# A decoder layer on 8 cores: own rows as the last key block, an earlier load of x_mine, norm 1 in five pieces

### What is the reference?

```python
proj = x @ w_in
q, k, v, qi, ki, wi, gate_b, gate_c, h = split(proj)      # q, k, v, qi: 8 heads x 64; ki: 64; wi: 8
q, k, qi, ki = rope(q), rope(k), rope(qi), rope(ki)
score = sum_h wi[h] * relu(qi[h] @ ki.T / 8)              # causal, top 256 keys of each row
attn = softmax(q @ k[top256].T / 8) @ v[top256]
conv = gate_b * causal_conv3(gate_c * h)
mixed = concat(rms_norm(attn), rms_norm(conv)) * gain
x = layer_norm(alpha * x + mixed @ w_out)                 # norm 1
gate, up = split(x @ w_gate_up)                           # 2 x 2816
x = layer_norm(alpha * x + (silu(gate) * up) @ w_down)    # norm 2
```

### What was edited?

Each core now gets the row blocks in its own order, its own block last; the rope tables and the causal mask follow that order. `own` and its rope table go, and qi, q and b use block 7. The padding before and after qi goes. x_mine is loaded behind v's weights, with no wait for b, and scaled later on ScalarE. Norm 1 has pieces of 1, 1, 2, 2 and 2 blocks of 128 columns, all turned before the first product; its padding is 36 transposes in front of the turns and 8 behind them; GpSimd waits for z1 before it makes its next low part.

```diff
+X1_GROUPS = [(0, 1), (1, 2), (2, 4), (4, 6), (6, 8)]
-WARM_START, WARM_NORM, WARM_QI = 44, 24, 8
+WARM_START, WARM_NORM, WARM_X1 = 44, 36, 8
-    names += [("x", b) for b in range(3, NB)] + [("own", 0)] + [("qi", i) for i in range(4)]
+    names += [("x", b) for b in range(3, NB)] + [("qi", i) for i in range(4)]
+OWN_BLOCK = NB - 1
...
+            b = OWN_BLOCK if name in ("qi", "q") else int(name[1])
+            cos, sin = cos_all[:, b, :], sin_all[:, b, :]
...
@@ sync
-            sp.dma_start(rope_mine[:], rope_own).then_inc(rope_loaded, 16)
...
-            for c in range(AT["q", 2], AT["wo", 4]):
+            for c in range(AT["q", 2], AT["b", 0]):
                 load(c)
-            sp.wait_ge(proj_ready, UNIT["b"] + 1)
             sp.dma_start(x_mine[:], x_rows).then_inc(mine_loaded, 16)
-            for c in range(AT["wo", 4], AT["c", 2]):
+            for c in range(AT["b", 0], AT["c", 2]):
                 load(c)
@@ tensor
-                    low_made(pe, AT["own", 0] if b is None else AT["x", b])
+                    low_made(pe, AT["x", OWN_BLOCK if b is None else b])
...
                 if i == 0:
-                    pe.wait_ge(proj_out, UNIT["qi"] + 1)
-                    keep_clock(WARM_QI, 6)
                     pe.wait_ge(t_free, TURN["qi"] + 1)
                     pe.wait_ge(ki_low, 1)
+                    pe.wait_ge(proj_out, UNIT["qi"] + 1)
...
-            keep_clock(WARM_QI, 6)
             project("qi")
...
-            def turn_z1(p):
-                pe.wait_ge(z1_ready, p + 1)
-                for c in range(2):
-                    t = pe.transpose(ps[:, p, c * P:(c + 1) * P], z1[:, p * PW + c * P:p * PW + (c + 1) * P], ident[:])
+            def turn_z1(g):
+                pe.wait_ge(z1_ready, g + 1)
+                first, last = X1_GROUPS[g]
+                for k in range(first, last):
+                    t = pe.transpose(z1_turn(g)[:, k - first, :], z1[:, k * P:(k + 1) * P], ident[:])
                 t.then_inc(z1_turned, 1)
...
-                    if j == 0 and k % 2 == 0:
-                        for p in range(2) if k == 0 else range(k // 2 + 1, min(k // 2 + 2, PIECES)):
-                            turn_z1(p)
-                        pe.wait_ge(x1_low, k // 2 + 1)
+                    if j == 0:
+                        if k == 0:
+                            for g in range(len(X1_GROUPS)):
+                                turn_z1(g)
+                            keep_clock(WARM_X1, 6)
+                        pe.wait_ge(x1_low, 1 + [k < last for _, last in X1_GROUPS].index(True))
@@ scalar
             copy_out("b")
-            act.wait_ge(mine_loaded, 16)
-            act.activation(x_mine[:], x_mine[:], ACT.Copy, scale=ALPHA).then_inc(mine_scaled, 1)
             highs(AT["c", 0])
...
             copy_out("v6")
             copy_out("v7")
+            act.wait_ge(mine_loaded, 16)
+            act.activation(x_mine[:], x_mine[:], ACT.Copy, scale=ALPHA).then_inc(mine_scaled, 1)
...
-            for p in range(PIECES):
-                act.wait_ge(z1_turned, p + 1)
-                for k in (2 * p, 2 * p + 1):
...
+            for g, (first, last) in enumerate(X1_GROUPS):
+                act.wait_ge(z1_turned, g + 1)
+                for k in range(first, last):
...
@@ gpsimd
             root(rstd[:, 0:1], var_eps[:, 0:1]).then_inc(root_ready, 1)
+            pool.wait_ge(z1_ready, len(X1_GROUPS))
             lows(FIRST_GU + POOL_GU)
@@ vector
-            for p in range(PIECES):
-                n = slice(p * PW, (p + 1) * PW)
+            for first, last in X1_GROUPS:
+                n = slice(first * P, last * P)
                 dve.tensor_scalar(z1[:, n], y[:, n], mv[:, 0:1], rstd[:, 0:1], ALU.subtract, ALU.mult).then_inc(z1_ready, 1)
-            for p in range(PIECES):
-                x1_lower(p)
+            for g in range(len(X1_GROUPS)):
+                x1_lower(g)
```

More of the change, by code:

```diff
@@ L96 @@
 FIRST = [c for c in SPLIT if NAMES[c][0] == "k" or NAMES[c] in (("x", 0), ("x", 1))]
-IN_RING = [c for c in SPLIT if NAMES[c][0] not in ("x", "own", "ki") and NAMES[c] not in (("qi", 0), ("qi", 1))]
-WEIGHTS = [c for c, (kind, _) in enumerate(NAMES) if kind not in ("x", "own", "ki", "qi")]
+IN_RING = [c for c in SPLIT if NAMES[c][0] not in ("x", "ki") and NAMES[c] not in (("qi", 0), ("qi", 1))]
+WEIGHTS = [c for c, (kind, _) in enumerate(NAMES) if kind not in ("x", "ki", "qi")]
 W_ROW = {c: n for n, c in enumerate(WEIGHTS)}
@@ L104 @@
 EARLY = {("k", 3): 0, ("x", 1): 1, ("x", 2): 2, ("ki", 0): 3, ("x", 3): 4, ("x", 4): 5, ("x", 5): 0, ("x", 6): 1,
-         ("x", 7): 2, ("own", 0): 3}
+         ("x", 7): 2}
+OWN_BLOCK = NB - 1
 def ring_slots():
@@ L211, in rope_tables, with build @@
     return np.cos(angle).astype(np.float32), np.sin(angle).astype(np.float32)
-def build(nc, wstream, wki, wqi, xs, own_x, conv_in, x_rows, rope_turned, rope_all, rope_own, causal, params, norms, out):
+def build(nc, wstream, wki, wqi, xs, conv_in, x_rows, rope_turned, rope_all, causal, params, norms, out):
     ctx = ExitStack()
@@ L241, in build @@
         x_lo = at("x_lo", X + 32 * KB, [P, NB, KT, P], F32R)
-        own_hi = at("own_hi", OW, [P, KT, P], F32R)
-        own_lo = at("own_lo", OW + 4 * KB, [P, KT, P], F32R)
         w_hi = [at(f"w_hi{n}", W + RINGB * n, [P, QI_CHUNK], F32R) for n in range(RING)]
@@ L275, in build @@
         sin_all = at("sin_all", REST + 512 + KB, [P, NB, 32], F32)
-        rope_mine = at("rope_mine", REST + 512 + 2 * KB, [P, 2, 32], F32)
         small = at("small", REST + 768 + 2 * KB, [P, 142], F32)
@@ L385, in raw_of @@
             t = raw[RAW_SLOT[c]]
-            if kind in ("x", "own"):
+            if kind == "x":
                 return t[:, 0:CHUNK].rearrange("p (k s) -> p k s", k=KT)
@@ L396, in parts @@
                 return x_hi[:, i], x_lo[:, i]
-            if kind == "own":
-                return own_hi[:], own_lo[:]
             if kind == "ki":
@@ L469, in gate_bank, with z1_turn @@
             return 4 + (j + 2) % 3
+        def z1_turn(g):
+            return ps[:, g, 0:PW].rearrange("p (k s) -> p k s", s=P)
         def x1_rows(half):
@@ L526, in load @@
                     low_made(sp, RAW_BEFORE[c])
-                if kind == "own":
-                    src = own_x
-                elif kind == "x":
+                if kind == "x":
                     src = xs[i]
@@ L568, in _ @@
                 load(c)
-            sp.wait_ge(z1_turned, PIECES)
+            sp.wait_ge(z1_turned, len(X1_GROUPS))
             for n in range(2):
@@ L585, in rows_of @@
                 return x_hi[:, b, k, :], x_lo[:, b, k, :]
-            def mine(k):
-                return own_hi[:, k, :], own_lo[:, k, :]
             def first_made(c, first):
@@ L619, in project @@
                     hi, lo = (part[:, k % 2 * width:(k % 2 + 1) * width] for part in parts(c))
-                    rows = mine(k) if b is None else rows_of(b, k)
+                    rows = rows_of(OWN_BLOCK if b is None else b, k)
                     for i, (row, part) in enumerate(((rows[0], hi), (rows[0], lo), (rows[1], hi))):
@@ L1066, in _ @@
             highs(FIRST_GU + 6)
-            for p in range(PIECES):
-                act.wait_ge(z1_turned, p + 1)
-                for k in (2 * p, 2 * p + 1):
-                    act.activation(x1_turn[:, k, :], ps[:, p, (k - 2 * p) * P:(k - 2 * p + 1) * P], ACT.Identity,
+            for g, (first, last) in enumerate(X1_GROUPS):
+                act.wait_ge(z1_turned, g + 1)
+                for k in range(first, last):
+                    act.activation(x1_turn[:, k, :], z1_turn(g)[:, k - first, :], ACT.Identity,
                                    scale=norm1[:, k:k + 1], bias=norm1[:, KT + k:KT + k + 1]).then_inc(x1_made, 1)
-                act.wait_ge(x1_made, 2 * p + 2)
-                act.activation(x1_hi[:, 2 * p:2 * p + 2, :], x1_turn[:, 2 * p:2 * p + 2, :], ACT.Copy).then_inc(x1_high, 1)
+                act.wait_ge(x1_made, last)
+                act.activation(x1_hi[:, first:last, :], x1_turn[:, first:last, :], ACT.Copy).then_inc(x1_high, 1)
             def scale_x1():
@@ L1143, in rotate @@
                 pool.wait_ge(rotated, ROTATED[name] + 1)
-            pool.wait_ge(rope_loaded, 48)
+            pool.wait_ge(rope_loaded, 32)
             rotate("k0")
@@ L1378, in scaled, with x1_lower @@
                                          ALU.mult, ALU.add).then_inc(finished, 1)
[L1380 to L1383, removed]
+            def x1_lower(g):
+                cut = slice(*X1_GROUPS[g])
+                dve.wait_ge(x1_high, g + 1)
+                dve.tensor_tensor(x1_lo[:, cut, :], x1_turn[:, cut, :], x1_hi[:, cut, :].bitcast(F32), ALU.subtract
+                                  ).then_inc(x1_low, 1)
             for i, n in enumerate(ENDS):
@@ L1462 @@
     cos, sin = rope_tables()
-    rope_turned = np.stack([np.concatenate([cos.T, cos.T]), np.concatenate([sin.T, -sin.T])])
```

(11 more changed lines are left out.)

### What did one profiled run look like?

How to read it: one execution, slowest core, us unless ns; L and a number is a source line. 1 busy time by engine, 2 the same in 40 slices (tenths; PEclk the granted TensorE clock), 3 DMA queues, 4 the chain that set the end, 5 groups by cost and what they waited for, 6 DMA issues and landing times.

```text
span 316.4 us, 4412 instructions; the slowest of 8 cores (309.0 to 316.4 us)
## 1 busy us (share of the span) xinstructions
PE 297.3 (94%) x1628; PEld 252.1 (80%) x1628; DVE 244.2 (77%) x364; ACT 175.5 (55%) x253; POOL 104.1 (33%) x89
## 2 busy tenths in 40 slices
PE   8699999999999999979999999959999999999990
PEld 8578997768878888858998998847888888888880
DVE  0667886699999999969925547745998898889946
ACT  2666655775554041270148667337977777777720
POOL 1060029975099960050139918810000000000001
PEclk9999999999999999989999999968999999999996
DMA  6999925008900000896175398961999999999301
GB/s 178 251 301 310 274 90 183 19 3 204 325 5 0 0 2 1 239 308 252 52 270 210 120 311 266 316 254 32 317 288 331 329 349 339 314 315 371 139 0 66
DMA packets 18037, 62.77 MB, mean 198 GB/s; under 512 B 2400, under 2 KB 2656, under 8 KB 18016
## 3 DMA queue, kind: packets, MB, share of 16 engines
q1 hardware_dynamic: 18016, 62.49, 61.1%
HBM read 61.96 MB, written 0.52 MB: 198 GB/s over the span
## 4 chain that ended last, share of the span: by engine, by line
PE 75%; DMA 7%; DVE 6%; ACT 3%; POOL 3%; issue 3%; SPq 1%; DVEq 0%; POOLq 0%; ACTq 0%
PE banks L630 21%; PE banks L580 11%; PE banks L582 11%; PE banks L581 11%; DMA raw<-wstream 5%; PE banks L685 5%; PE banks L778 4%; DMA raw_b<-xs 2%; PE banks L768 2%; PE banks L627 2%; PE banks L701 1%; PE banks L705 1%; DVE scores L1250 1%; PE banks L755 1%; PE banks L655 1%
## 5 line engine op out<-in xcount | busy, mean ns | idle before, releaser
L444 ACT ACTIVATE w_hi<-raw 128x1024 fp32r<-128x1024 f32 (+2 forms) x55 | 54.3, 1028 | 7.8 <-DMA raw<-wqi 2.8
L630 PE MATMUL banks<-w_hi,x_hi 128*128 128x512 f32 x128 | 51.6, 403 | 4.8 <-ACT v L926 2.3
L630 PE MATMUL banks<-w_hi,x_lo 128*128 128x512 f32 x128 | 51.8, 405 | 0.0
L630 PE MATMUL banks<-w_lo,x_hi 128*128 128x512 f32 x128 | 51.0, 399 | 0.0
L453 DVE TENSOR_TENSOR w_lo<-raw,w_hi 128x1024 fp32r<-128x1024 f32 (+2 forms) x40 | 47.1, 1211 | 5.0 <-ACT w_hi L444 4.7
L453 POOL TENSOR_TENSOR w_lo<-raw,w_hi 128x1024 fp32r<-128x1024 f32 x15 | 36.6, 2463 | 20.1 <-ACT w_hi L444 20.0
L1263 DVE TENSOR_SCALAR_CACHE_REDUCE mask<-scores,small 128x1024 bf16<-128x1024 f32 x31 | 39.6, 1278 | 1.0
L1131 POOL TENSOR_TENSOR small<-small 128x1 f32<-128x1 f32 x4 | 3.6, 905 | 111.4 <-DVE small L1359 105.7
L580 PE MATMUL banks<-w_hi,x_hi 128*128 128x512 f32 x88 | 37.0, 420 | 1.9 <-DVE x_lo L1382 1.9
L582 PE MATMUL banks<-w_hi,x_lo 128*128 128x512 f32 x88 | 35.6, 405 | 0.0
L581 PE MATMUL banks<-w_lo,x_hi 128*128 128x512 f32 x88 | 35.5, 403 | 0.0
(11 more groups left out here) (184 smaller groups left out, 618.0 us busy)
## 6 DMA issues: line engine op xcount, KB each, us to landing
raw<-wstream SPq DMA_DIRECT2D x61, 512.0 KB, 9.9
raw_b<-wstream SPq DMA_DIRECT2D x21, 512.0 KB, 9.5
raw_s<-wstream SPq DMA_DIRECT2D x16, 512.0 KB, 10.6
raw_b<-xs SPq DMA_DIRECT2D x5, 512.0 KB, 7.1
raw<-wqi SPq DMA_DIRECT2D x4, 520.0 KB, 10.5
raw_s<-xs SPq DMA_DIRECT2D x2, 512.0 KB, 10.0
gains<-norms SPq DMA_DIRECT2D x2, 512.0 KB, 15.6
conv_x<-conv_in SPq DMA_DIRECT2D x1, 520.0 KB, 11.0
```

What stands on the lines that cost most here:

```text
L444: act.activation(high, whole, ACT.Copy).then_inc(w_high, 1)
L630: mm = pe.matmul(dst, row, part, start=first, stop=last)
```

### How long did it take before?

| | |
|---|---|
| time, median of 3 runs | 316.09 us (315.03 to 326.98) |
| profiled execution: its own time | 318.15 us |
| profiled execution: span of the slowest core, core 3 | 316.4 us |
| spans of cores 0 to 7 | 309.0, 315.1, 309.6, 316.4, 315.3, 310.4, 309.4, 314.2 us |
| mean granted clock of cores 0 to 7 | 0.991, 0.975, 0.990, 0.976, 0.975, 0.985, 0.991, 0.980 |
| busy on core 3: TensorE, VectorE, ScalarE, GpSimd | 94%, 77%, 55%, 33% |
| chain that ended last | TensorE 75%, DMA 7%, VectorE 6%, ScalarE 3%, GpSimd 3%, issue 3% |
| longest waits of TensorE | projection behind ScalarE's copy of v 2.3 us; norm 1: z1 2.0 us, x1's low part 1.9 us (two waits, the longer 1.5 us) |
| DMA, 222 to 308 us | 85% of the 16 engines, 282 GB/s |

### What was predicted before the run?

TensorE was taken to bound the kernel, 94% busy on core 3; savings of 1.3 + 2.3 + 1.7 + 5 = 10.3 us there and 4.5 us on core 0 put both near 305 us; forecast 306.0 us, range 302.5 to 310.5.

### Faster or slower?

The kernel now needs 1.4% more time.

| | before | changed |
|---|---|---|
| time, median | 316.15 us (4 runs) | 328.97 us (319.8 to 337.3, 4 runs) |
| ratio of comparable runs | | 1.0141, interval 1.0082 to 1.0200: slower by 1.4%, within 2% |
| slowest core of the profiled execution | 316.4 us | 318.0 us |

The ratio rests on the changed kernel's runs of 319.8 and 320.65 us, in which both dies are about equally long; it leaves out those of 337.3 us. All four runs have pairs of cores at a lowered clock, and this is the finding, so it is kept in view from here on: of 16 pairs (cores 0 and 1, 2 and 3, and so on), 12 have a mean granted clock under 0.96. In each of the two runs of 337.3 us one pair is at 0.836, the other cut pairs of all four runs are at 0.920 to 0.934.

A forecast was written before the change was run, and what follows sets the result against it.

The forecast's parts named there:

- The rival of the prediction: Norm 1's padding fails to hold the clock, its extra 20 transposes stand on the path: about 312 us; within 2%: 0.16.
- The padding around qi and the own copy: Before and after qi: two groups of eight padding transposes go, 1.3 us of 1.7; the own copy brings nothing directly.
- The early x_mine: Before v7: w_out's transfers start about 20 us sooner, saving 2.3 us idle and 1.7 us clock on core 3.
- Norm 1: From norm 1's padding to the first gate: first product at 208.4, end near 215.3, some 5 us sooner on core 3.
- The sum: Whole kernel: 10.3 us saved on core 3 and 4.5 us on core 0, both landing near 305 us.
- The step that failed: Feed-forward stage: fully busy on TensorE, its loads following, so it should shift whole; no size of its own.

The follow-up runs named there:

- no padding: The changed kernel without the 36 and 8 padding transposes of norm 1: 318.8, 319.3, 320.1 us with a cut pair, 308.8 and 309.7 us without.

### Why was the prediction wrong?

The forecast was 306.0 us (302.5 to 310.5) and faster by over 2% with a chance of 0.82. The first measurement gave 329 us at the median, and a ratio of 1.0141 from its two shorter runs: slower, though within 2%.

**The cause of the measured outcome** is a lasting fall of TensorE's granted clock to 0.81 on pairs of cores (0 and 1, 2 and 3, and so on). A pair is called cut when its mean granted clock over the run is under 0.96. In the profiled run cores 0 and 1 fall at about 192 us and cores 4 and 5 at about 208 us, with TensorE busy right before, and stay at 0.81 to the end; they end at 316.2 to 318.0 us, the four cores at 1.00 end at 303.8 to 305.7 us. Twelve of the 16 pairs of the four runs had it. On another chip the same kernel took 307.2 to 308.0 us in the three runs without a cut pair, 0.9749 of the kernel before, and 320.7 to 323.0 us in the three with one: the cut is worth 13 to 15 us, more than all that the change saves.

It can be worth more, and then it begins far earlier. If the clock falls once and stays down, a pair's mean clock tells how long it was down: 0.920 goes with the 126 us seen on core 0. By the same sum, an estimate, ten of the twelve cut pairs fell at about 190 to 210 us, but the pair at 0.836 in each of the two runs of 337.3 us had been cut for some 285 us, from about 50 us on. The changed kernel asks for x_mine only at 68 us and starts the product with w_out at 183 us, so neither its early load nor what follows from it began these two. The kernel before shows the like on another chip, pairs at 0.832 and 0.848 in its runs of 341.5 and 340.6 us.

0.81 is neither of the two levels, 1.2 and 2.4 GHz, that the traces before had shown; 0.81 of 2.4 GHz is 1.95 GHz. The Trainium skill, "TensorE: Matmul & The Clock Gate", section "Seeing it yourself", tells of a peak-current limiter that takes a whole die to 13/16 of the clock once three of its cores run dense matmuls, and holds it there while the load lasts. The trace agrees on the level (0.81) and on its lasting. It does not agree on the die: cores 2 and 3 stayed at 1.00 beside cores 0 and 1 at 0.81; nor on three dense cores being enough, as TensorE was busy on all eight for the whole of 70 to 120 us at 1.00.

**What sets it off is open.** The counts point at the early load of x_mine, which they do not show to be the cause. Before, its late load made one core of each pair stall 2 us ahead of v7, and the cores of a pair entered the product with w_out 4 to 6 us apart; with the change all eight enter it within 2 us. On one chip, 7 of 12 runs of kernels with the early load had a cut pair (3 of 6 of the change, 4 of 6 with the old norm 1), against 3 of 11 of the kernel before and none of 6 with the change and only x_mine's load put back late. Over the two chips on which variants were compared: 10 of 21 runs with the early load (norm 1 as before 0 of 4 and 4 of 6, no padding 3 of 5, the change 3 of 6), against 5 of 32 with the late one (before 1 of 7 and 3 of 11, norm 1 alone 1 of 4, x_mine late 0 of 4 and 0 of 6). The first measurement adds 4 of 4 with the early load, and with the late one the kernel before, of whose four runs one took 326.98 us. At best it is a shift of odds, not a switch: the kernel before is cut now and then, and on a third chip all 44 pairs of both kernels were under 0.96. The counts are small: on one chip 3 of 6 runs of the change against 3 of 11 of the kernel before show no difference. Nearness is not enough: with norm 1 put back as it was and the rest of the change kept, two cores 0.2 us apart stayed at 1.00. Whether it is the nearness of the cores, the fuller work of the early load as such, or chance, was not separated; nor why one chip never cut the variant with the old norm 1 and another did so in four runs of six. That all four runs of the first measurement were cut may be bad luck in part: on two other chips the change took 0.975 and 0.978 of the time before, the second with the clock lowered in every run of both kernels.

**The rival of the prediction**, that the padding of norm 1 would fail to hold the clock and stand on the path, did not come about: where no pair was cut the clock in 203 to 216 us was 1.00, against 0.74 to 0.87 in the kernel before. The dense norm 1 is not what it takes either: with norm 1 alone changed one run of four had a cut pair, with the dense norm 1 and x_mine late none of ten, and with norm 1 as before but the rest of the change four of ten.

Point by point:

- The padding around qi and the own copy, forecast 1.3 us. About right: the cores that had not stalled enter the product with w_out 1.3 to 2.2 us sooner.
- The early x_mine, forecast 2.3 us of idle and 1.7 us of clock, 4.0 us, on a stalled core. The size was about right where nothing is cut: on one chip the change has a ratio of 0.9749 and with the late x_mine 0.9879, a difference of 0.013, or 4.1 us of 316, give or take 2 us. Its split into wait and clock is not confirmed: there core 3 waited 2.4 us and its granted clock stayed at 1.00 from 140 to 165 us, and in the kernel before, core 7 stalled and kept 1.00 as well; and w_out's rows were asked for 13 us sooner, not 20. What the step left out is that it brings the cores of a pair level.
- Norm 1, forecast 5 us, with 3 to 3.5 us on a core that was less slowed. Measured 4.3 us on core 3 from the start of the padding to the first gate (17.6 to 13.3 us), and 4 us for the kernel with norm 1 alone changed (312.4 against 316.4 us). Slightly too large: the first product waits for 0.7 us on VectorE, and it began 6.5 us after the padding did, not 5.8 us.
- The sum, 10.3 us on core 3 and 4.5 us on core 0, was about met by the cores without a cut: core 3 went from 316.4 to 303.8 us, of which 3.0 us were already gained in the first loads, before qi, where the sum has nothing; and in a profiled run without a cut core 0 ended at 305.2 us (309.0 before). The kernel's time in runs without a cut pair, 307.2 to 308.0 us, lies inside the range, 1 to 2 us above the 306.0. The sum counts spans, and a run's own time is some 1.8 us longer than its slowest span (319.8 against 318.0 us).
- **The step that failed** is "the feed-forward stage is fully busy on TensorE ... so it should shift whole". It took the granted clock of 1.00, shown while half of the cores were late, for a fixed property of that stage. The sum put the lasting fall of the clock at nothing. On a cut core the stretch from 192 us to the end took 126 us instead of 112; where nothing was cut, the stage did shift whole: from the first gate to the end core 3 took 96.2 us before and 96.1 us after. The kernel before had given a sign that its time can jump: one of its three runs took 326.98 us.
- The range and the chances left no room for it: the upper end was 310.5 us, where no run with a cut pair took under 317 us, and a cut appeared in 14 of the 25 runs with the early load, the third chip left aside.

### What carries over to other kernels?

With eight cores on TensorE at full clock, a time has two parts: the work, and whether the chip lets all cores run it at 1.00. Read the clock and span of every core in several runs, and on more than one chip, before a difference of some per cent is put down to the code: the same change read 1.014, 0.975 and, with the clock lowered in every run, 0.978 of the kernel before. A mean clock also dates the fall, if it falls only once, and so tells which part of the program cannot have started it.

A stall that only some cores have can keep neighbours apart. Removing it saves about 4 us on the slowest core here, and the counts suggest, without showing it, that it can raise the odds of a lasting cut worth 13 to 15 us.

### What did the hardware show that was not expected?

- A third level of the granted clock, 0.81, that comes in pairs of cores (0 and 1, 4 and 5 in the profiled run), not in dies. At that clock 512-column products start every 0.26 us instead of 0.23, 13% slower.
- Chips differ in it: on one, 1 of 28 pairs of the kernel before had it (316.4 us), on another 4 of 44, on a third all 44 were under 0.96 (327.7 us), with a clock that comes and goes.
- A VectorE operation took six times its usual length beside a GpSimd one. Before, the shortest of the four pieces of z1 took 402 ns, the median 403 ns and the longest 2421 ns, while GpSimd made a low part; with GpSimd held back all five take 343 to 409 ns. First the GpSimd operation and the pieces before, then the pieces after, core 3 (duration min, median, max in ns):

```profile
204.79 2.34 POOL L453 TENSOR_TENSOR w_lo<-raw,w_hi 128x1024 fp32r<-128x1024 f32 x1
...
L1396 DVE TENSOR_SCALAR z<-y,small x4: 402/403/2421, 204.9 to 207.8; 128x256 f32<-128x256 f32 x4
```

```profile
L1395 DVE TENSOR_SCALAR z<-y,small x5: 343/407/409, 196.7 to 197.9; 128x256 f32<-128x256 f32 x3, 128x128 f32<-128x128 f32 x2
```

By the Trainium skill, "SBUF — State Buffer", section "Who interferes with whom", a `tensor_scalar` in its two-port mode and GpSimd block each other for a whole instruction, and whoever issues first goes first. The trace agrees on the blocking and the order: GpSimd's 2.34 us operation began at 204.79 us, just ahead of the first piece at 204.86 us, and that piece ended only after it. That z1 is made in that mode is not shown by the trace. In the changed kernel the two do not overlap, as GpSimd's next low part waits 1.69 us for z1.
